# A visit mark in the accumulated rows of a top-2 mixture of experts, and three row operations at other places in a chunk

### Which function is being tuned?

```python
def expert_ffn(xb, wg, wu, wd):
    return (jax.nn.silu(xb @ wg) * (xb @ wu)) @ wd      # 1024 -> 512 -> 1024

def hier_moe(x, ...):
    grp = jnp.argmax(g_logits, axis=-1)                  # 1 of 4 groups
    top_v, top_i = lax.top_k(e_in, TOP_K_INNER)          # 2 of its 8 experts
    gates = p_grp * jax.nn.softmax(top_v, axis=-1)
    ...
    y = jax.ops.segment_sum(y_sorted * g_sorted[:, None], tok_sorted, num_segments=N)

x  = x + mixer(RMSNorm(x))
x  = x + hier_moe(RMSNorm(x))
y  = rms_norm(x, final_norm_g)
```

### What was edited?

Accumulator rows become 16 elements longer (1040 instead of 1024). The tail of a row is zero at first, filled by one transfer of 64-byte pieces in the prologue, and is 1 in every row that is scattered back. From the mark of the fetched row VectorE makes two row numbers: `idx_a`, which is out of range (and so skipped) on a second visit, and `idx_y`, which is out of range on a first. So each row is scattered either to the accumulator or to the output. In a chunk the addition moves from behind the first gated product to behind the second, the squares from behind the second gate activation to behind the fourth, and the scaling from behind the third gated product to behind the first copy of the down projection. The copy of `idx_y` moves from GpSimd to VectorE, and the wait for the previous output store with it. The first accumulator scatter no longer waits for the addition of the second half.

```diff
+DW = D + 16
+FAR = 65536
-        acc = nc.dram_tensor("acc_rows", [NTOK, D], F32).ap()
+        acc = nc.dram_tensor("acc_rows", [NTOK, DW], F32).ap()
...
+            sp.wait_ge(zeroed, 1)
+            sp.dma_start(acc.rearrange("(n p) d -> p n d", p=P)[:, :, D:],
+                         none_yet.rearrange("p (n d) -> p n d", d=DW - D)).then_inc(table_ready, 16)
             sp.dma_start(w_out_v, a["w_out"].rearrange("(k p) n -> p k n", p=P)).then_inc(const_w2, 16)
...
-                    sp.dma_start(rows(acc, g, t), xr[:, t]).then_inc(acc_stored[t], 16)
+                    sp.dma_start(rows(acc, g, t)[:, 0:D], xr[:, t]).then_inc(acc_stored[t], 16)
...
             def roots(n):
-                pool.wait_ge(y_stored, 32 * n + 32)
                 pool.wait_ge(ysq_ready, 2 * n + 3)
-                carried(6 * n + 2)
-                nc.gpsimd.tensor_copy(idx_y[:], idx_out[:]).then_inc(iy_ready, 1)
+                carried(7 * n + 3)
...
             def store_rows(n, c):
+                pool.wait_ge(iy_ready, n + 1)
                 pool.wait_ge(yfin_ready, 2 * n + 2)
...
+            def row_numbers(n):
+                nc.gpsimd.tensor_copy(tok2[:, :, 0:1], idx_out[:, :, 0:1]).then_inc(tok_link, 1)
+                pool.wait_ge(tok_link, n + 1)
+                nc.gpsimd.tensor_tensor(tok2[:, :, 1:2], tok2[:, :, 0:1], far[:], ALU.add).then_inc(tok_ready, 1)
...
             with pool.Fori(0, chunks) as q:
-                pool.wait_ge(added, 2 * q + 2)
-                carried(6 * q + 1)
+                pool.wait_ge(ia_ready, q + 1)
                 for h in range(2):
-                    pool.indirect_dma_start(acc, bass.IndirectOffsetOnAxis(ap=idx_out[:, h, 0:1], axis=0),
+                    pool.wait_ge(added, 2 * q + 1 + h)
+                    carried(7 * q + 1 + h)
+                    pool.indirect_dma_start(acc, bass.IndirectOffsetOnAxis(ap=idx_a[:, h, 0:1], axis=0),
                                             ysb[:, h, :], None,
                                             bounds_check=NTOK - 1, oob_is_err=False).then_inc(part_stored, 16)
...
                 fetch_rows()
+                row_numbers(q + 1)
...
             def chunk(q, size):                                  # ScalarE
                 for f in range(KE):
                     bank = wait_full(act, "chunk", q, f"gu{f}")
                     nc.scalar.activation(sg[:, f, 0:size], bank[:, 0:size], ACT.Silu).then_inc(sg_ready, 1)
-                    if f == 1:
-                        row_squares(q)
+                row_squares(q)
                 x_columns("chunk", q, size)
...
             def add_rows(n):                                     # VectorE
                 dve.wait_ge(part_loaded, 32 * n + 32)
+                dve.wait_ge(tok_ready, n + 1)
+                V.scalar_tensor_tensor(out=idx_a[:], in0=part[:, :, D:D + 1], scalar=float(FAR), in1=tok2[:, :, 0:1],
+                                       op0=ALU.mult, op1=ALU.add).then_inc(ia_ready, 1)
+                V.scalar_tensor_tensor(out=offy[:], in0=part[:, :, D:D + 1], scalar=-float(FAR), in1=tok2[:, :, 1:2],
+                                       op0=ALU.mult, op1=ALU.add).then_inc(oy_ready, 1)
                 for h in range(2):
...
             def norm_rows(n):
+                dve.wait_ge(y_stored, 32 * n + 32)
+                dve.wait_ge(oy_ready, n + 1)
+                V.tensor_copy(idx_y[:, :, 0:1], offy[:]).then_inc(iy_ready, 1)
                 dve.wait_ge(yrs_ready, n + 2)
-                dve.wait_ge(y_stored, 32 * n + 32)
...
             def chunk(q, size):                                  # VectorE, in the loop over f
-                    if f == 0:
+                    if f == 1:
                         add_rows(q)
-                    if f == 2:
-                        norm_rows(q)
                 for j in PAIRS:
                     bank = wait_full(dve, "chunk", q, f"y{j}")
                     V.tensor_copy(yT[:, 2 * j:2 * j + 2, 0:size], pair(bank, size)).then_inc(read("chunk", f"y{j}"), 1)
+                    if j == 0:
+                        norm_rows(q)
```

More of the change, by code:

```diff
@@ L215, in hymba_step @@
         idx_y = sb("idx_y", [HF, 2, 2], U32)
+        idx_a = sb("idx_a", [HF, 2, 1], U32)
+        tok2 = sb("tok2", [HF, 2, 2])
+        offy = sb("offy", [HF, 2, 1])
+        far = sb("far", [HF, 2, 1])
         o = KD * DE
@@ L223, in hymba_step @@
         xg = ri[:].rearrange("p a b c -> p (a b c)")[0:HF].rearrange("p (h d) -> p h d", h=2)
-        part = gate_m[0:HF, 0:2].rearrange("p a b c -> p (a b c)").rearrange("p (h d) -> p h d", h=2)
-        yfin = gate_m[0:HF, 2:4].rearrange("p a b c -> p (a b c)").rearrange("p (h d) -> p h d", h=2)
+        gate_f = gate_m[:].rearrange("p i a b -> p (i a b)")
+        part = gate_f[0:HF, 0:2 * DW].rearrange("p (h d) -> p h d", h=2)
+        yfin = [gate_f[0:HF, 2 * DW:2 * DW + D], xcT[0:HF].rearrange("p a b -> p (a b)")]
         o = 0
@@ L234, in hymba_step @@
         o += KD * CH
-        ysb = w_out[0:HF, o:o + 2 * D].rearrange("p (h d) -> p h d", h=2)
-        o += 2 * D
+        ysb = w_out[0:HF, o:o + 2 * DW].rearrange("p (h d) -> p h d", h=2)
+        o += 2 * DW
         junk = w_out[0:HF, o:o + D]
         g1row = vn[0:1].rearrange("p t d -> p (t d)")
+        none_yet = aT.rearrange("p a b -> p (a b)")[:, 2 * CH:2 * CH + NTILE * (DW - D)]
         tinit = aT.rearrange("p a b -> p (a b)")[:, 0:2 * CH].bitcast(U32).rearrange("p (n t) -> p n t", t=2)
@@ L303, in hymba_step @@
         io_ready = sem("io_ready")
+        zeroed = sem("zeroed")
+        marks_ready = sem("marks_ready")
+        tok_link = sem("tok_link")
+        tok_ready = sem("tok_ready")
+        ia_ready = sem("ia_ready")
+        oy_ready = sem("oy_ready")
         part_loaded = sem("part_loaded")
@@ L528, in _ @@
                                          pattern=[[1, P]], channel_multiplier=-1))
+            nc.gpsimd.memset(none_yet, 0.0).then_inc(zeroed, 1)
             nc.gpsimd.memset(tinit, 0).then_inc(pool_link, 1)
@@ L588, in _ @@
             group(0, GT, 0, GT)
-            pool.wait_ge(table_ready, 16 * 5)
+            pool.wait_ge(table_ready, 16 * 6)
             with pool.Fori(1, NPG - 1) as g:
@@ L662, in store_rows @@
                     pool.indirect_dma_start(a["y"], bass.IndirectOffsetOnAxis(ap=idx_y[:, h, 0:1], axis=0),
-                                            yfin[:, h, :], None,
+                                            yfin[h], None,
                                             bounds_check=NTOK - 1, oob_is_err=False).then_inc(y_stored, 16)
+            def row_numbers(n):
+                nc.gpsimd.tensor_copy(tok2[:, :, 0:1], idx_out[:, :, 0:1]).then_inc(tok_link, 1)
+                pool.wait_ge(tok_link, n + 1)
+                nc.gpsimd.tensor_tensor(tok2[:, :, 1:2], tok2[:, :, 0:1], far[:], ALU.add).then_inc(tok_ready, 1)
+            pool.wait_ge(marks_ready, 3)
             pool.wait_ge(none_loaded, 16)
             fetch_rows()
+            row_numbers(0)
             with pool.Fori(0, chunks) as q:
-                pool.wait_ge(added, 2 * q + 2)
-                carried(6 * q + 1)
+                pool.wait_ge(ia_ready, q + 1)
                 for h in range(2):
-                    pool.indirect_dma_start(acc, bass.IndirectOffsetOnAxis(ap=idx_out[:, h, 0:1], axis=0),
+                    pool.wait_ge(added, 2 * q + 1 + h)
+                    carried(7 * q + 1 + h)
+                    pool.indirect_dma_start(acc, bass.IndirectOffsetOnAxis(ap=idx_a[:, h, 0:1], axis=0),
                                             ysb[:, h, :], None,
@@ L680, in _ @@
                 pool.wait_ge(nx_loaded, 16 * q + 16)
-                pool.wait_ge(iy_ready, q + 1)
                 pool.wait_ge(part_stored, 32 * q + 32)
-                carried(6 * q + 3)
+                carried(7 * q + 4)
                 nc.gpsimd.tensor_copy(idx_out[:], idx_nx[:]).then_inc(io_ready, 1)
                 pool.wait_ge(io_ready, q + 1)
-                carried(6 * q + 4)
+                carried(7 * q + 5)
                 fetch_rows()
+                row_numbers(q + 1)
                 pool.wait_ge(ix_loaded, 16 * q + 48)
                 wait_full(pool, "chunk", q, "xT3")
-                carried(6 * q + 5)
+                carried(7 * q + 6)
                 gather()
                 load_index(q + 1, idx_nx, nx_loaded)
-                store_rows(q, 6 * q + 6)
-            carried(6 * chunks + 1)
+                store_rows(q, 7 * q + 7)
+            carried(7 * chunks + 1)
+            carried(7 * chunks + 2)
             roots(chunks)
-            pool.wait_ge(iy_ready, chunks + 1)
-            store_rows(chunks, 6 * chunks + 3)
+            store_rows(chunks, 7 * chunks + 4)
             pool.wait_ge(xg_loaded, 32 * chunks + 64)
@@ L958, in group @@
                 if seg == "first":
-                    act.wait_ge(table_ready, 16 * 5)
+                    act.wait_ge(table_ready, 16 * 6)
```

(17 more changed lines are left out.)

### Where does the old version spend its time?

One profiled execution on the slowest core, in us unless ns is written; L12 is line 12 of the kernel. 1 busy time (PEld: TensorE's weight loads), 2 busy tenths in 40 slices (PEclk: granted clock), 3 DMA queues, 4 the chain that ended last, 5 costly groups with the idle time before them and its releaser, 6 DMA issues. The chain is left out here.

```text
span 1763.0 us, 29227 instructions
## 1 busy us (share of the span) xinstructions
PE 1684.0 (96%) x10578; PEld 1433.8 (81%) x10578; DVE 740.2 (42%) x1898; ACT 414.5 (24%) x867; POOL 494.4 (28%) x883
## 2 busy tenths in 40 slices
PE   7999999999999999997589999999999999999994
PEld 5767676767677676765589999999999999999994
DVE  3436363546464553635332333333333333333333
ACT  2414131313122131312122222221222222222121
POOL 1001111111111010111244243434344444454453
PEclk9999999999999999998699999999999999999997
DMA  9410202011010101026567889899999999999981
GB/s 294 161 72 4 92 0 95 0 60 36 36 59 36 59 12 72 1 61 174 173 207 252 294 297 311 307 321 294 321 333 327 340 321 315 334 328 325 313 295 47
DMA packets 148196, 325.29 MB, mean 185 GB/s; under 512 B 32269, under 2 KB 35246, under 8 KB 148152
## 3 DMA queue, kind: packets, MB, share of 16 engines
q1 hardware_dynamic: 115256, 253.68, 42.4%
q0 software_dynamic: 32896, 71.01, 13.1%
HBM read 284.40 MB, written 66.72 MB: 199 GB/s over the span
## 5 line engine op out<-in xcount | busy, mean ns | idle before, releaser
L871 PE MATMUL ps<-w_out_sb,w_in_sb 128*128 128x156 f32 (+4 forms) x3072 | 396.3, 287 | 3.2 <-DMA w_in_sb<-in_w_up 2.0
L871 PEld LDWEIGHTS ps<-w_out_sb,w_in_sb 128*128 128x128 f32 x3072 | 388.0, 190 | 3.8 <-issue 3.8
L345 POOL TENSOR_TENSOR pad<-mhalf 128x1 f32<-128x1 f32 x263 | 56.8, 216 | 1085.6 <-ACT h2T L919 239.2
L728 PE MATMUL ps<-cols_sb,w_in_sb 128*128 128x256 f32 (+1 forms) x1728 | 358.8, 368 | 0.7 <-ACT cols_sb L926 0.7
L728 PEld LDWEIGHTS ps<-cols_sb,w_in_sb 128*128 128x128 f32 x1728 | 312.4, 190 | 43.4 <-issue 3.8
L790 PE MATMUL ps<-w_out_sb,cols_sb 128*128 128x512 f32 x544 | 236.8, 596 | 5.5 <-DVE cols_sb L1206 5.5
L790 PEld LDWEIGHTS ps<-w_out_sb,cols_sb 128*128 128x128 f32 x544 | 103.3, 191 | 132.7 <-issue 126.8
L1381 DVE TENSOR_TENSOR w_out_sb<-ps,w_out_sb 128x128 f32<-128x128 f32 (+4 forms) x128 | 39.4, 307 | 299.1 <-ACT w_out_sb L1023 299.1
L1389 DVE COPY w_out_sb<-ps 128x256 f32<-128x256 f32 (+4 forms) x128 | 58.7, 459 | 226.7 <-PE ps L883 226.7
L883 PE MATMUL ps<-w_out_sb,w_in_sb 128*128 128x156 f32 (+4 forms) x1024 | 132.5, 291 | 9.1 <-DVE w_out_sb L1381 9.0
L883 PEld LDWEIGHTS ps<-w_out_sb,w_in_sb 128*128 128x128 f32 x1024 | 129.2, 192 | 9.7 <-issue 9.5
(11 more groups left out here) (201 smaller groups left out, 1784.3 us busy)
## 6 DMA issues: line engine op xcount, KB each, us to landing
w_in_sb<-in_w_gate SPq DMA_DIRECT2D x32, 2048.0 KB, 15.7
w_in_sb<-in_w_up SPq DMA_DIRECT2D x16, 2048.0 KB, 23.5
w_in_sb<-in_w_down SPq DMA_DIRECT2D x16, 2048.0 KB, 21.7
rows_sb<-in_w_up SPq DMA_DIRECT2D x16, 2048.0 KB, 22.7
cols_sb<-in_w_down SPq DMA_DIRECT2D x16, 2048.0 KB, 21.0
rows_sb<-in_x SPq DMA_DIRECT2D x34, 512.0 KB, 3.6
acc_rows<-rows_sb SPq DMA_DIRECT2D x17, 512.0 KB, 2.7
h_rows<-cols_sb SPq DMA_DIRECT2D x17, 512.0 KB, 2.8
```

The lines of the kernel that those rows point to most:

```text
L345: return eng.tensor_tensor(pad[:, n:n + 1], mhalf[:, 0:1], mhalf[:, 0:1], ALU.mult)
L728: mm = pe.matmul(bank[:, cc * n:(cc + 1) * n], w_in_v[:, k, col:col + P], hT[:, k, 0:n], start=(k == 0), stop=(k == KD - 1))
L871: mm = pe.matmul(bank[:, m * CH:m * CH + size], w[:, k, f * P:(f + 1) * P], xTm[:, k, :, 0:size // 2], start=(k == 0), stop=(k == KD - 1))
```

### How fast was the old version?

| | before |
|---|---|
| median of 3 runs | 1767.97 us (1765.75 to 1770.94) |
| the profiled execution | 1764.65 us, span 1763.0 us |
| TensorE busy | 1684.0 us, 96% of the span |
| VectorE, ScalarE, GpSimd busy | 740.2 (42%), 414.5 (24%), 494.4 us (28%) |
| granted TensorE clock | 0.98 of full, mean |
| HBM read, written | 284.40 MB, 66.72 MB |
| indirect (software) DMA queue | 71.01 MB in 32896 packets |

### What was predicted before the run?

TensorE was taken as the expert stage's limit. Gains of 7.5 and 5 us (12.5), less 1.5 at the end and 0.5 in the prologue, gave net 10.5 us off 1768: 1757.5 us, range 1750 to 1767.

### Did it help?

The edit saved 1.0% of the run time.

| | before | after |
|---|---|---|
| median | 1767.59 us (1765.75 to 1770.94, 4 runs) | 1752.62 us (1750.32 to 1754.48, 4 runs) |
| ratio to before | | 0.990, 95% interval 0.9878 to 0.9923 |
| profiled execution, span | 1764.65 us, 1763.0 us | 1752.44 us, 1750.8 us |
| indirect DMA queue | 71.01 MB, 32896 packets | 54.10 MB, 32896 packets |

The kernel became 15 us faster by the medians (0.8%; the ratio in the table says 1.0%), where 10.5 us were forecast. The profiled pair differs by 12.2 us. The packets of skipped rows are still counted, but 16.9 MB of their bytes are gone; the profile page's line on HBM written (66.72 MB before, 67.23 MB after) doesn't show the saving, the queue's own line does.

A forecast was written before the change was run, and what follows sets the result against it.

The forecast's parts named there:

- Halving the stores pays nothing by bytes alone: Expert stage: TensorE is the limit, busy 96 to 100%, so halved scattered row stores gain nothing despite DMA engines at 97%.
- The late product waits: Six TensorE waits for VectorE's gated product, 6.3 us together, from scaling held up by a late root; 5 us expected to go.
- The first chunk's 7.7 us: First chunk's down projection waits 7.7 us for VectorE's gated product; with only the addition ahead, TensorE starts some 7.5 us earlier.
- The longer end: At the end, part fetch and output store issue later as roots wait for later squares; 1.5 us charged, including two index operations.
- The prologue: The 64-byte mark fill stands ahead of a load and joins a semaphore VectorE waits on; 0.5 us charged.
- The rival: Rows fetched later in a saturated queue hold addition and two products, 0.5 us in each of 32 chunks; about 1774 us; slower 0.07.

### Why was the prediction right about the direction and wrong about the bytes?

The main cause of the measured 15 us is the halved row stores: by a mark that tells a row's second visit from its first, each row goes either to the accumulator or to the output, and no longer to both. With the same instructions and every row stored on both visits the changed kernel takes 1763.04 us instead of 1752.62, 10.4 us more; with the addition, squares and scaling at their old places the same step is 1769.88 against 1755.57 us, 14.3 us. The moves within the chunk are worth 6.8 us when all rows are stored (1769.88 to 1763.04, intervals 0.9997 to 1.0022 and 0.9943 to 0.9975) and 3.0 us when they are not (1755.57 to 1752.62, intervals that overlap, so perhaps nothing).

The moves are not weak by themselves, though. Made in the kernel before, with no mark at all, they took it from 1770.18 to 1758.99 us, 11.2 us; the mark without the moves took it to 1755.57 us, 14.6 us; both together won 15. The two remove much of the same idle time of TensorE, so their gains don't add up.

Point by point:

- *Halving the stores pays nothing by bytes alone.* This step failed. It read TensorE as the only limit because its waits named VectorE and hardly a DMA (14.0 us against 2.0). In the late stretch of the kernel before the DMA engines were busy for 97%, and up and down weights took 28 to 31 us to land (medians). Up weights are issued when the chunk two places earlier is through with its own, about 34 us before they are needed: those issued at 1656.90 us landed after 30.3 us, for a first matmul at 1690.50; those issued at 1603.64 us took 36.3 us, and TensorE waited for them (the issue, its time to landing, the matmul, in the kernel before):

```profile
1603.64 11.66 SPq L476 DMA_DIRECT2D w_in_sb<-in_w_up  x1
```

```profile
w_in_sb<-in_w_up SPq DMA_DIRECT2D x1, 2048.0 KB, 36.3
```

```profile
1640.06 16.18 PE L871 MATMUL ps<-w_out_sb,w_in_sb 128*128 128x128 f32 x128 [1.96 <-DMA w_in_sb<-in_w_up]
```

So TensorE and the DMA engines were limits side by side, with a margin of some 3 us for the one load and none for the other. With fewer bytes the same loads land in 21 to 23 us and TensorE waits for none.

- *The late product waits, 6.3 us, come from the scaling ahead of the last product, and moving it wins 5.* The place of the wait was right: with the scaling alone moved, all the late ones went, and product waits fell from 14.0 to 1.5 us. The worth was too high: waits for weights grew from 2.0 to 5.6 us, so about 2.7 of the 6.3 us were kept, and that kernel took 1759.38 us against 1770.18. With the mark alone, and the scaling at its old place, the late waits went as well: there GpSimd no longer waits for the output store ahead of the roots, and VectorE's waits for roots fell from 26.3 to 5.8 us. Two cures for one wait do not add up.
- *The first chunk's 7.7 us go, about 7.5 won.* Right: the down projection started 23.3 us behind the first gate matmul instead of 30.6, 7.3 us sooner. Here no cure but the order helped; with the mark alone 7.1 us stayed. Most of it was the scaling: moved alone, it left 1.5 us. What wasn't counted is the clock: behind that wait the granted clock was 0.51 and 64 matmuls took 11.90 us instead of 10.02, another 1.9 us, and behind the wait for weights another 1.7 us. That a clock gate follows how busy TensorE has been is what the Trainium skill says in "TensorE: Matmul & The Clock Gate", under "What's actually happening"; the trace agrees, with TensorE idle from 888.4 to 896.1 us and the level of 1.2 GHz right behind it.
- *The longer end costs 1.5 us.* The mechanism was right, the size was not: 4.9 us, of which 3.8 come with the moves alone, without a mark. Squares behind the fourth activation delay the roots, and behind the roots on GpSimd's queue stand the row fetch and the output store; the last addition waited for the first (3.2 us behind TensorE's last matmul instead of 0.9) and the last scaling for the second. The forecast charged one delay, and there were two in a row. With the squares one activation earlier the end went from 27.3 to 22.7 us; the time was 1747.52 us, though its interval overlaps that of the change.
- *The prologue (a transfer that fills the marks with zero) costs 0.5 us.* Not seen. The expert stage began 2.8 us later, but kernels without the fill began between 865.3 and 868.6 us, so a cost of half a microsecond can't be told from that spread.
- *The rival, additions that stall for rows fetched later.* It did not come about: TensorE had no product wait left, although VectorE waited 10.9 us for fetched rows in five waits. Its 1774 us are 0.5 us in each of 32 chunks on top of the forecast 1757.5; counted beyond all that is won, as its words have it, the 16 us would give 1784.

So the forecast sum was 12.5 won and 2.0 lost; the traces have 19.9 won, 4.9 lost at the end and 2.8 by a later start. That the forecast time came within 5 us is in part luck: 7.4 us more were won and 5.7 us more lost than it had. What it described, the moves, measured 11.2 us alone; what it put at nothing, the bytes, measured 10.4 us in the change.

The Trainium skill says in "DMA: Bandwidth & Descriptors", under "Issuing engines are not separate DMA queues", that transfers started by the sync and by the GpSimd engine run on the same 16 DMA engines and interleave. The trace agrees: with all rows scattered again from GpSimd's queue, the up and down weights issued from SyncE's took 30.2 to 32.0 us to land instead of 20.9 to 22.9, and the gate weights 23.5 instead of 10.5.

Left open: whether the mark's own work costs anything. All rows stored with the mark and the moves took 1763.04 us, the moves without any mark 1758.99 us; the intervals overlap (0.9943 to 0.9975, 0.9925 to 0.9961).

### What carries over to other kernels?

Before a busy DMA share of 97% is called harmless because the matmul engine hardly waits for a transfer, compare the time from issue to landing of the streamed weights with the time from their issue to their first use: here 28 to 31 us, once 36, against 34. Where two resources are near their limits, a wait on the one can hide a wait on the other, and a change that removes only the first gets back less than the wait's length. An operation moved later in a chunk for the sake of the matmuls can lengthen the last, uncovered pass (22.4 to 26.2 us with the moves alone), as what stands behind it on other engines' queues moves too.

### What did the runs show of the hardware?

- A row that an out-of-range index skips still counts as packets (32896 with and without), but hardly as bytes (71.56 MB with all rows stored, 54.10 MB with half of them, by the same instructions), and frees DMA time: weight landings of 30 to 32 us became 21 to 23.
- From 1400 to 1600 us the DMA share was 0.98 to 0.99 with all rows stored and with half of them; it told nothing of the slack gained, while the landing times did.
- The length of a wait of TensorE does not tell what it costs in clock behind it. Behind 7.7 us the next 64 matmuls took 11.90 us, behind 7.1 us (the mark alone) 12.52 us, against 10.02 us without a wait. Behind 2.07 us the next 16 matmuls took 2.97 us with the scaling alone moved, and 2.05 us with all three moves. Ahead of the first down projection 1.50 us were followed by 11.70 us for the 64 matmuls with the scaling alone moved, 1.38 us by 10.02 us with the change and its squares earlier. A wait of 2.62 us (the change with all rows stored) cost nothing further.
